# Hybrid encoder layer on 8 cores: row sums by matmul, normalising on VectorE, and all of attention's reciprocals as logarithm and exponential on ScalarE

### What does this kernel compute?

```python
hn   = rms_norm(h, norm_pre)                       # h / sqrt(mean(h^2) + eps) * gain
u_s, z_s, q, k, v, z_n = split(hn @ w_in)          # six blocks of 512 columns
y_s  = s5_bidirectional(u_s, ...)                  # 32 groups, 64 complex states, both directions
y_s  = gelu(y_s); y_s = y_s * sigmoid(y_s @ w_glu + b_glu) * silu(z_s)
y_n  = neighborhood_attention_2d(q, k, v, rpb) * silu(z_n)   # softmax over an 8 x 16 window
h    = h + rms_norm(concat(y_s, y_n) @ w_out, norm_post)
e    = rms_norm(p @ w_ple, ple_norm)
h    = h + sigmoid(h @ w_ple_gate) * e
```

### What does the change do?

In `block_u` the three additions per step on VectorE are gone, and `mean` becomes eight matmuls with the constants that add up in PSUM, straight from the squares. `bchunk` moves between the two evictions of `u`, the scaling of `wk` ahead of the evictions of the last step, and the last product (L321) from GpSimd to VectorE, after all evictions. In `block_m` the products of `normed` move from GpSimd to VectorE, after the fourth unit of each even step. In `block_a` there are six buffers `E` instead of four, `weighted` runs four items behind `scores` instead of two, the last table is taken through exp at item 64 instead of 16, no group's reciprocal is left on VectorE (the list `odd` is empty), VectorE first multiplies the numerator by `z` into a new float32 tile `nz`, and GpSimd makes the last product, of `nz` and the reciprocal, into `mixn`. `block_t` is the same.

```diff
@@ block_u
             if s >= 2:
-                e.wait_ge(s_ssum, s - 1)
+                B.wait_full(e, ("ms", s - 2))
...
-                e.wait_ge(s_ssum, s + 1)
                 B.wait_empty(e, k)
-                B.filled(k, q.matmul(B.f32(k), lhsT=ones[:], rhs=ssum[s % 2][:], start=True, stop=True))
+                for kt in range(8):
+                    if kt % 4 == 0:
+                        e.wait_ge(s_sq, 2 * s + 1 + kt // 4)
+                    ins = q.matmul(B.f32(k), lhsT=ones[:], rhs=sq[s % 2][:, kt, :], start=(kt == 0), stop=(kt == 7))
+                B.filled(k, ins)
...
-            adds(0)
             for s in range(16):
+                if s == 15:
+                    P.d_wk.wait(e, 0)
...
                 evict("u", s, 0)
-                if s + 1 < 16:
-                    adds(s + 1)
+                if s in d_chunk:
+                    bchunk(d_chunk[s])
                 evict("u", s, 1)
@@ block_m, VectorE (was on GpSimd)
+                    if i == 3 and k % 2 == 0 and k <= 14:
+                        normed(k // 2)
@@ block_a
+NE = 6
+LAG = 4
...
-            odd = [x for x in range(36) if x % 9 in (1, 3, 5, 7)]
+            odd = []
...
-                q.tensor_tensor(out=r, in0=r, in1=z, op=ALU.mult).then_inc(s_rz, 1)
+                q.tensor_tensor(
+                    out=X.mixn[:, hp, :].rearrange("p (j c r) -> p j c r", j=8, c=8)[:, :, :, r0:r0 + nr],
+                    in0=nz[m % 2][:, 0:64 * nr].rearrange("p (c r j) -> p j c r", c=8, r=nr),
+                    in1=rd[m % 2][:, 0:64 * nr].rearrange("p (c r j) -> p j c r", c=8, r=nr), op=ALU.mult).then_inc(s_mix, 1)
...
-            for n in range(NI + 4):
-                if n >= 6 and n % 4 == 2:
-                    logs((n - 6) // 4)
+            for n in range(NI + LAG + 4):
+                if n >= LAG + 4 and n % 4 == 0:
+                    logs((n - LAG - 4) // 4)
...
-                if n == 16:
+                if n == 64:
                     d_tab8.wait(e, 0)
...
-                if n >= 4:
-                    e.wait_ge(s_pv, n - 3)
+                if n >= NE:
+                    e.wait_ge(s_pv, n - NE + 1)
...
-                if n >= 2:
-                    weighted(n - 2)
+                if n >= LAG:
+                    weighted(n - LAG)
...
+                q.tensor_tensor(out=o, in0=v, in1=z, op=ALU.mult).then_inc(s_nz, 1)
```

More of the change, by code:

```diff
@@ L188, in block_u @@
         sq = [sbt(nc, st, "sq%d" % i, [128, 8, 512], BF16) for i in range(2)]
-        ssum = [sbt(nc, st, "ssum%d" % i, [128, 512], BF16) for i in range(2)]
         rs = sbt(nc, st, "rs", [128, 8, 512], F32)
@@ L316, in pool_prog @@
                     P.d_wk.start(q.dma_start(out=P.wk[:], in_=dr["wk"]))
-            e.wait_ge(s_halo, 16)
-            P.d_x[0].wait(e, 3)
-            for h in range(2):
-                xs = xb[0][:, 4 * h:4 * h + 4, :]
-                q.tensor_tensor(out=xs, in0=xs, in1=P.rsn[:, 0, :].unsqueeze(1).broadcast_to([128, 4, 512]),
-                                op=ALU.mult).then_inc(P.s_hn, 1)
         def act_prog(q):
@@ L579, in dve_prog @@
                 if s in d_chunk:
[L580 removed]
                     cchunk(d_chunk[s])
[L582 to L586 removed]
+            e.wait_ge(s_halo, 16)
+            P.d_x[0].wait(e, 3)
+            for h in range(2):
+                xs = xb[0][:, 4 * h:4 * h + 4, :]
+                q.tensor_tensor(out=xs, in0=xs, in1=P.rsn[:, 0, :].unsqueeze(1).broadcast_to([128, 4, 512]),
+                                op=ALU.mult).then_inc(P.s_hn, 1)
         with nc.Block() as block:
@@ L1010, in unit, with normed @@
                             q.engine_nop().then_inc(s_qn, 1)
+            def normed(i):
+                wait_xn(e, i)
+                x = xb[xbuf(i)]
+                for h in range(2):
+                    xs = x[:, 4 * h:4 * h + 4, :]
+                    q.tensor_tensor(out=xs, in0=xs, in1=P.rsn[:, i + 1, :].unsqueeze(1).broadcast_to([128, 4, 512]),
+                                    op=ALU.mult).then_inc(s_hn, 1)
             def matrices(k):
@@ L1197, in block_a @@
         s_ln = c.sem("a_ln")
[L1198 removed]
+        s_nz = c.sem("a_nz")
         s_mix = c.sem("a_mix")
```

83 lines of the change are left out of this document (31 added, 52 removed).

### Where does the old version spend its time?

One profiled execution on the slowest core, in us unless ns is written; L12 is line 12 of the kernel. 1 busy time (PEld: TensorE's weight loads), 2 busy tenths in 40 slices (PEclk: granted clock), 3 DMA queues, 4 the chain that ended last, 5 costly groups with the idle time before them and its releaser, 6 DMA issues. The chain is left out here.

```text
span 1412.7 us, 21528 instructions; the slowest of 8 cores (1398.0 to 1412.7 us)
## 1 busy us (share of the span) xinstructions
PE 1036.9 (73%) x6624; PEld 512.1 (36%) x6624; DVE 1004.7 (71%) x1405; ACT 630.2 (45%) x975; POOL 284.2 (20%) x279
## 2 busy tenths in 40 slices
PE   2666768735679797797878544666754999999986
PEld 0222323313345353453545322333331444444442
DVE  1678889687576777777775225777773788888884
ACT  1453334202344343443534265656553656566542
POOL 2000000052020211202100001122120344554443
PEclk9788888978799998998999856777675999999998
DMA  9947877983233433343324464654205344443331
GB/s 182 179 75 149 167 148 142 202 147 79 67 105 118 120 88 87 104 143 94 96 83 133 142 201 113 178 154 128 72 27 137 108 134 141 140 132 122 117 108 60
DMA packets 87135, 173.91 MB, mean 123 GB/s; under 512 B 17776, under 2 KB 58864, under 8 KB 82672
## 3 DMA queue, kind: packets, MB, share of 16 engines
q1 hardware_dynamic: 80256, 128.10, 28.9%
q0 software_dynamic: 6768, 44.44, 19.5%
HBM read 153.76 MB, written 61.08 MB: 152 GB/s over the span
## 5 line engine op out<-in xcount | busy, mean ns | idle before, releaser
L1353 PE MATMUL ps<-sb_E,sb_Vb 128*64 128x256 bf16 (+4 forms) x1088 | 99.9, 311 | 74.8 <-DVE sb_E L1382 70.0
L1382 DVE TENSOR_TENSOR sb_E<-sb_E,sb_x 128x1024 bf16<-128x1024 bf16 (+3 forms) x128 | 83.7, 671 | 83.9 <-ACT sb_E L1306 83.4
L1306 ACT ACTIVATE sb_E<-ps 128x1024 bf16<-128x1024 f32 (+5 forms) x144 | 113.6, 811 | 57.2 <-PE ps L1329 56.3
L1629 PE MATMUL ps<-sb_wgate,sb_h1T 128*128 128x512 bf16 x512 | 118.1, 384 | 13.2 <-DVE sb_h1T L1650 11.4
L884 PE MATMUL ps<-sb_x,sb_wk 128*128 128x512 bf16 x288 | 86.9, 456 | 50.8 <-DVE sb_zg L1005 38.5
L406 PE MATMUL ps<-sb_x,sb_wu 128*128 128x512 bf16 x480 | 121.8, 418 | 0.0
L1353 PEld LDWEIGHTS ps<-sb_E,sb_Vb 128*64 128x64 bf16 x1088 | 59.7, 135 | 112.2 <-issue 109.3
L1071 DVE TENSOR_TENSOR_SCAN sb_R<-sb_rho,sb_wr 128x256 f32<-128x256 f32 x64 | 94.3, 1474 | 6.6
L1524 POOL TENSOR_TENSOR sb_et<-sb_et,sb_h 128x1024 f32<-128x1024 f32 x32 | 91.1, 2848 | 11.8 <-DVE sb_et L1639 11.8
L1329 PE MATMUL ps<-sb_Qb,sb_Kb 64*128 64x256 bf16 (+3 forms) x544 | 60.1, 305 | 44.2 <-DMA sb_Kb<-k_d 24.8
L1273 POOL TENSOR_TENSOR sb_rd<-sb_rd,sb_Zb 128x512 f32<-128x512 f32 (+1 forms) x36 | 41.9, 1165 | 222.7 <-DVE sb_rd L1391 146.7
(11 more groups left out here) (206 smaller groups left out, 2205.2 us busy)
## 6 DMA issues: line engine op xcount, KB each, us to landing
sb_xo<-xo SPq DMA_DIRECT2D x32, 512.0 KB, 4.1
out<-sb_et SPq DMA_DIRECT2D x32, 512.0 KB, 3.3
sb_x<-xs POOLq DMA_DIRECT2D x15, 1024.0 KB, 11.8
sb_x<-xn POOLq DMA_DIRECT2D x9, 1024.0 KB, 9.0
u_d<-sb_ust SPq DMA_DIRECT2D x128, 64.0 KB, 2.8
sb_Ub<-u_d SPq DMA_DIRECT2D x32, 256.0 KB, 4.8
v_d<-sb_Vs SPq DMA_DIRECT2D x9, 768.0 KB, 6.7
sb_Vb<-v_d SPq DMA_DIRECT2D x9, 768.0 KB, 11.3
```

What stands on the lines that cost most here:

```text
L1306: B.emptied(k, q.activation(out=E[n % 4][:, 0:2 * m].rearrange("p (h m) -> p h m", h=2), in_=B.pair(k).rearrange("p (h m) -> p h m", h=2)[ ...
L1353: ins = q.matmul(ps[rows, o0:o0 + c7], lhsT=lhsT, rhs=E[n % 4][:, x0:x0 + c7], start=(n % 4 == 0 and kb == 0), stop=(n % 4 == 3 and kb == ...
L1382: q.tensor_tensor(out=ev, in0=ev, in1=tv, op=ALU.mult).then_inc(s_prob, 1)
L1629: ins = q.matmul(B.pair(k)[:, 512 * h:512 * h + 512], lhsT=h1T[(t - 1) % 2][:, kt, :], rhs=X.wgate[:, kt, 512 * h:512 * h + 512], start=(k ...
```

### How long did it take before?

| what | us |
|---|---|
| median of three runs (1415.26 to 1415.97) | 1415.93 |
| the profiled execution, its own time | 1414.26 |
| its span on the slowest core (core 5), first to last instruction | 1412.7 |
| spans of the eight cores | 1398.0 to 1412.7 |
| busy in the span: PE, DVE, ACT, POOL | 1036.9, 1004.7, 630.2, 284.2 |
| mean granted clock of TensorE on core 5 | 0.866 |

### What did the forecast say?

It took TensorE to be limited by VectorE in block_u, block_m and block_a, with GpSimd operations holding VectorE. Gains 27 + 4 + 12 + 44 + 55 = 142 us off 1414.3 gave 1272, forecast 1274 us, range 1247 to 1304.

### What happened to the run time?

Faster: a run takes 8.6% less time than it did.

The changed kernel takes 1295.65 us at the median of four runs, the kernel before 1415.95 us on the same chip; the ratio is 0.914 (0.911 to 0.917). That is 120 us less. The forecast was 1274 us with a range of 1247 to 1304: faster as predicted and inside the range, but 22 us above the point. One of the four runs, at 1353 us, fell on a die with a lower clock; the ratio leaves it out. The profiled execution took 1293.81 us, its slowest core (2) has a span of 1292.3.

The account below looks back on a forecast made before the run.

Parts of the forecast that it names:

- block_u, -27: In block_u, sums of squares no longer wait for VectorE, which has 5.0 us less work per step pair: 27 us less.
- the gap, -4: Between block_u and block_m, wk scaled earlier and the product on VectorE leave 8 of 12.3 us idle: 4 us less.
- a rival that costs 20 us everywhere: Transfers limit block_u and the start of block_m; 20 of 27 and 6 of 12 us stay: 1300 us, chance 0.13.
- Start of block_m, -12: At block_m's start, a scaling and the first scans on VectorE are no longer delayed by GpSimd: 12 us less.
- Rest of block_m, -44: In block_m, six TensorE waits of 6.4 us and the slow matmuls after go, 0.8 us exposed each: 44 us less.
- block_a, -55: In block_a, table wait 10 us less, full groups at 5.2 us 41 less, last groups 4 less: 55 us less.
- block_t, 0: block_t, 345 us with TensorE busy for 306, was carried over as unchanged: 0 us.
- Rival 1: In block_a, GpSimd's new product takes 2.6 us and VectorE waits it out; 20 us back, 1294 us, chance 0.18.
- the scans: Sign in block_m: every scan near its undisturbed time, 2.55 us for four.
- The length of block_u: Sign in block_u: the stage near 216 us.
- the equal steps of block_m: Sign in block_m: steps in pairs of equal length, with two VectorE products of about 2.3 us in each even step.
- my nine tenths: Sign in block_a: ScalarE busy for over nine tenths of the full groups, at 5.2 us a group.

Follow-up runs that it names:

- the early `wk`: The changed kernel with GpSimd's load of the weight wk issued at step 4 of block_u instead of step 12; 1285.3 us, ratio 0.907.

### Why was the prediction right or wrong?

The time lies in the range, 22 us above the point: two terms were 10 us too large each, block_t lost 4, block_a won 6 more, and the slowest core won 4 less than the mean one. By steps:

- **block_u, -27, and the gap, -4: together -21 on the mean core, -10 on the slowest.** The count held where nothing was late, 24.2 us for a pair of steps, and the waits for squares fell from 62.8 to 4.6 us. What failed is the step that takes the stage's end to be VectorE's: I gave transfers 0.13 as a rival that costs 20 us everywhere. It costs 10 on the mean core and 20 on the cores that set the time, and 9 of the 10 hang on one load beside the stores of one chunk. The rows to see it were in the timeline of SyncE's queue, which I had not read: on core 5 before, a batch of eight stores behind the same two loads took 13.88 us where the one before took 3.77; the change moved a wait of VectorE for a store in front of an eviction, and I had named nothing queued behind it. With the early `wk` block_u gives 30 us, 3 more than forecast.
- **The gap, -4, by itself: nothing.** What filled it was not VectorE's scaling or product but a store's landing. I had the row of 12.27 us and named the busiest engine beside it, not what released it. Without the load beside that store the gap is 6.3 us.
- **Start of block_m, -12: -10, near, and by the path named.** TensorE's long wait for `Bs` began the next step 66.3 to 68.6 us after the block's first matmul before, and 55.7 to 57.8 us in the changed kernel: 10 us. With block_m's change alone it is the same, so it hangs on that change.
- **Rest of block_m, -44: -35 on the mean core.** The mechanism was right, as block_m's change alone shows; the exposure of the two new products was mis-sized. I charged 0.8 of their 4.5 us; an even step is now 2.9 us longer than an odd one, so 2.9 of them are exposed. The old delay was larger than I had it too, 9.5 us in such a pair instead of 8.2, and so a pair won 6.5 us where I had 7.4. That is 5 of the 9 us missing. The forecast charged only the six pairs that had the wait; the first full pair had none, and became 2 us longer (47.8 to 49.9 on core 2). The last 2 are open.
- **block_a, -55: -61.** The full groups came out at 5.26 us in the mean on core 2 (5.05 to 5.39 on the eight cores) where I had 5.2, so that term was right in its sum by luck and wrong in its parts. I had ScalarE as the bound at 4.7 us, and 0.5 for friction between the engines. Where nothing is late, a group takes 4.60 us, and VectorE sets it, held by GpSimd's product; ScalarE needs 4.44, and there is no friction. What I had added for it is two or three waits for Q, up to 7.9 us each, for transfers, what they leave behind, and the last table's exp in one group. 28 groups at 5.26 instead of 6.65 are 39 us of the 61; the first and last groups and the last table's wait gave 22, where I had 14.
- **block_t, 0: +4.** I carried it over unchanged. Its code is, but the order in which VectorE's addition and GpSimd's product meet is not: GpSimd comes first in 13 tiles of 32 instead of 9, and each time the addition takes some 1.7 us more. It is the same holding as in block_m, which I had read there and had not looked for here.
- **Rival 1** had the product nearly right (2.6, measured 2.3) and the holding of VectorE too: it put VectorE at 4.5 us a group, and 4.60 was measured. What it had wrong is the price: the chain came to no more than VectorE's own time, 0.16 us over ScalarE's, where it had 0.7. The point of 1294 that it gave is near the result for another reason.
- **Signs.** Of those I named, the scans, the products and TensorE's clock came as forecast, and the waits for squares nearly (4.6 us are left). The length of block_u, the gap and the equal steps of block_m did not. ScalarE was busy for 0.87 of the full groups, under my nine tenths, and 0.97 where no transfer was late.

### What carries over to other kernels?

Before an operation is moved ahead of another, read what it waits for in its worst case on the worst core, stores included: a harmless wait becomes one of TensorE's the moment an eviction stands behind it. When the stage's DMA share is as high as here, 0.8, look at single bursts in the issuing queue, and move a load before adding buffers; then look at the next 50 us, since a moved load can cost there what it won. In a chain of engines, count the bare work of the fullest one, and give it the distance and buffers to reach it: either edit alone won only about half here. Count it in a stretch without waits: over 128 us VectorE and ScalarE seemed equally busy, and only the 40 us in which nothing was late showed which of them was full. And when an engine's work is moved, look again at every operation that it shares time with GpSimd for, in later blocks too.
